# Multiplying by the row (1 + g2) on VectorE at the experts' output instead of in the combine stage

**Profiler page.** How to read it: one execution, slowest core, us unless ns; L and a number is a source line. 1 busy time by engine, 2 the same in 40 slices (tenths; PEclk the granted TensorE clock), 3 DMA queues, 4 the chain that set the end, 5 groups by cost and what they waited for, 6 DMA issues and landing times. The chain is left out here.

```text
span 1874.0 us, 25226 instructions
## 1 busy us (share of the span) xinstructions
PE 1583.0 (84%) x7206; PEld 1279.2 (68%) x7207; DVE 1150.6 (61%) x1404; ACT 798.0 (43%) x956; POOL 406.2 (22%) x339
## 2 busy tenths in 40 slices
PE   1999899998259788851899999999999999999563
PEld 1887688875048666641688888888888888887321
DVE  6564312123477999983547445886779665666498
ACT  2332300013434343322246445776678555565232
POOL 0001300012037556641111010110101110100295
PEclk9999888889579899965899999999999999999787
DMA  7673333311266566751549465997979776787495
GB/s 281 226 263 114 122 113 115 122 56 34 98 243 232 154 157 169 171 209 57 177 157 391 153 264 193 367 408 284 385 306 404 297 302 252 278 321 277 159 337 203
DMA packets 137533, 414.54 MB, mean 221 GB/s; under 512 B 14609, under 2 KB 39441, under 8 KB 134417
## 3 DMA queue, kind: packets, MB, share of 16 engines
q1 hardware_dynamic: 101280, 313.78, 46.6%
q0 software_dynamic: 18688, 58.77, 8.7%
q10 hardware_dynamic: 17520, 41.42, 5.7%
HBM read 338.68 MB, written 75.25 MB: 221 GB/s over the span
## 5 line engine op out<-in xcount | busy, mean ns | idle before, releaser
L1561 DVE TENSOR_TENSOR wx_lo<-stage,wx_hi 128x1024 fp32r<-128x1024 f32 x384 | 443.3, 1217 | 89.0 <-ACT wx_hi L1496 88.8
L1496 ACT ACTIVATE wx_hi<-stage 128x1024 fp32r<-128x1024 f32 x384 | 374.2, 1051 | 22.0 <-ACT yo L1510 22.0
L626 PE MATMUL h_ps<-u_hi,w_in_hi 128*128 128x512 f32 x384 | 159.3, 415 | 22.7 <-DVE u_lo L439 12.1
L1680 PE MATMUL gate_ps<-wx_hi,xe_hi 128*128 128x512 f32 x376 | 150.0, 399 | 7.1 <-DVE xe_lo L1566 4.9
L627 PE MATMUL h_ps<-u_lo,w_in_hi 128*128 128x512 f32 x384 | 154.6, 403 | 0.0
L1692 PE MATMUL y_ps<-wx_hi,h_hi 128*128 128x512 f32 x376 | 147.4, 392 | 8.3 <-DVE h_lo L1571 8.3
L628 PE MATMUL h_ps<-u_hi,w_in_lo 128*128 128x512 f32 x384 | 154.2, 401 | 0.0
L1680 PE MATMUL up_ps<-wx_hi,xe_hi 128*128 128x512 f32 x376 | 151.8, 404 | 2.5 <-DVE wx_lo L1561 2.5
L1682 PE MATMUL gate_ps<-wx_hi,xe_lo 128*128 128x512 f32 x376 | 148.2, 394 | 0.0
L1681 PE MATMUL gate_ps<-wx_lo,xe_hi 128*128 128x512 f32 x376 | 148.1, 394 | 0.0
L1682 PE MATMUL up_ps<-wx_hi,xe_lo 128*128 128x512 f32 x376 | 147.3, 392 | 0.0
(11 more groups left out here) (246 smaller groups left out, 3065.3 us busy)
## 6 DMA issues: line engine op xcount, KB each, us to landing
stage<-in_w_exp SPq DMA_DIRECT2D x384, 512.0 KB, 7.3
slots<-in_w_ada SPq DMA_DIRECT2D x48, 512.0 KB, 6.5
y_dram<-yo ACTq DMA_DIRECT2D x47, 512.0 KB, 6.6
slots<-in_conv_t SPq DMA_DIRECT2D x16, 1024.0 KB, 4.9
y_dram<-zero_i SPq DMA_DIRECT2D x8, 2048.0 KB, 15.4
w_raw<-in_w_in SPq DMA_DIRECT2D x24, 512.0 KB, 6.0
x_raw<-in_xT SPq DMA_DIRECT2D x8, 1024.0 KB, 6.6
mix_spill<-slots ACTq DMA_DIRECT2D x16, 512.0 KB, 3.4
```

The source lines that it names most:

```text
L626: nc.tensor.matmul(h_ps[n % NHB][:], h, u_hi[:, k, at], start=(k == 0), stop=False)
L1496: nc.scalar.activation(w_hi[:, i, :], stage[:, i, :], ACT.Copy).then_inc(hi_done[matrix], 1)
L1561: nc.vector.tensor_tensor(out=w_lo[:, i, :], in0=stage[:, i, :], in1=w_hi[:, i, :].bitcast(f32), op=ALU.subtract).then_inc(lo_done[matrix], 1)
L1680: nc.tensor.matmul(out, x_hi[:, k, :], w_hi[:, i, at], start=(k == 0), stop=False)
```

**Timings so far.**

- median of 3 runs: 1869.54 us (1864.46 to 1871.54)
- the profiled execution, its own time / its span: 1875.45 us / 1874.0 us
- busy over the span: TensorE / VectorE / ScalarE / GpSimd: 84% / 61% / 43% / 22%
- expert phase (from about 880 us to about 1745 us): VectorE `wx_lo` (x384): 443.3 us, 1217 ns each
- expert phase: ScalarE `wx_hi` (x384): 374.2 us, 1051 ns each
- expert phase: ScalarE waits for the down product before the copy out of PSUM (x47): 96.8 us
- combine phase: `f_ps` to the last store: about 1765 us to the end

**Computes.**

```python
def _grouped_moe(u, w_router, router_bias, wg, wu, wd):
    ...
    def expert_block(args):
        tok, e = args
        xb = x_pad[tok]
        h = jax.nn.silu(xb @ wg[e]) * (xb @ wu[e])
        return h @ wd[e]
    out = lax.map(expert_block, (buf_tok.reshape(NB, EXPERT_BLOCK), blk_e))
    out = out.reshape(P, D) * buf_w[:, None].astype(out.dtype)
    y = jnp.zeros((T + 1, D), out.dtype).at[buf_tok].add(out)[:T]
    return y.reshape(B, S, D)
...
        u2 = x * (1.0 + sc2) + sh2
        f = _grouped_moe(u2, w_router, router_bias, w_gate[l], w_up[l], w_down[l])
        x = _layer_norm(DEEPNORM_ALPHA * x + (1.0 + g2) * f, ln2_g[l], ln2_b[l])
```

**Change tried.** The row (1 + g2), which the combine phase used to build for itself, is built in the mix and router phase (a broadcast copy on VectorE, eight matmuls against the identity, a copy out of PSUM) and kept in SBUF to the end. In the expert phase the copy of each block's result out of PSUM moves from ScalarE (a plain copy) to VectorE (a multiplication by that row); ScalarE only issues the store, after VectorE is done. VectorE does it after the low parts of the up weights and before those of the down weights. In the combine phase the multiplication by the row falls away, and the residual is added straight from PSUM; the load of the norm's bias row moves from the end of the expert phase to the start of the combine phase.

```diff
--- before.py
+++ after.py
...
@@ -979,6 +979,8 @@
 
             dve.wait_ge(row_ps, 1)
             nc.vector.tensor_copy(g1_row[:], tr_ps[:]).then_inc(row_taken, 1)
+            nc.vector.tensor_copy(bc[0], mod[:, GT2 * KD:(GT2 + 1) * KD].rearrange("p (k a) -> p k a", a=1)
+                                  .broadcast_to([P, KD, P])).then_inc(bc_ready, 1)
             dve.wait_ge(row_taken, 1)
             for n in range(KD // 2):
                 pair = slice(2 * n, 2 * n + 2)
@@ -1001,6 +1003,8 @@
             link(nc.vector.tensor_tensor(out=b_u2[:], in0=tr_ps[:], in1=b_u2[:], op=ALU.add))
             settle()
             dve.sem_inc(row_taken, 1)
+            dve.wait_ge(row_ps, 4)
+            nc.vector.tensor_copy(g2_row[:], mm_ps[1][:]).then_inc(row_taken, 1)
             reset()
 
             def grouped(ap):
@@ -1288,7 +1292,12 @@
                 nc.tensor.matmul(pos_ps[:, 2, :], ones_b[:], mb[:, 1, :], start=False, stop=True).then_inc(pos_done, 1)
 
             step(0, 0)
-            pe.wait_ge(row_taken, 3)
+            pe.wait_ge(bc_ready, 4)
+            pe.wait_ge(row_taken, 2)
+            for k in range(KD):
+                ins = nc.tensor.matmul(mm_ps[1][:, k * P:(k + 1) * P], bc[0][:, k, :], ident[:], start=True, stop=True)
+            ins.then_inc(row_ps, 1)
+            pe.wait_ge(row_taken, 4)
             for t in range(1, 4):
                 step(t, t % 2)
             with pe.Fori(2, NT // 2) as q:
...
@@ -1454,8 +1463,7 @@
                 load(e - 1, DOWN)
             load(NE - 1, DOWN, known=True)
 
-            for dst, row in ((ln_g, ROW_G2), (ln_b, ROW_B2)):
-                sp.dma_start(dst[:], rows[row:row + 1, :].broadcast_to([P, D])).then_inc(s_rows, 16)
+            sp.dma_start(ln_g[:], rows[ROW_G2:ROW_G2 + 1, :].broadcast_to([P, D])).then_inc(s_rows, 16)
             for n in range(NBUF):
                 sp.dma_start(xa[n][:], x1_dram.rearrange("(t p) d -> t p d", p=P)[n]).then_inc(xa_in[n], 16)
 
@@ -1505,9 +1513,6 @@
 
             def store(b, half):
                 dst = y_t[bass.ds(b, 1)].rearrange("a p d -> (a p) d")
-                act.wait_ge(y_done, b + 1)
-                act.wait_ge(y_out[half], (b - half) * 8 + 16)
-                nc.scalar.activation(yo[half][:], y_ps[:], ACT.Copy).then_inc(yo_done, 1)
                 act.wait_ge(yo_done, b + 2)
                 act.dma_start(dst, yo[half][:]).then_inc(y_out[half], 16)
 
@@ -1569,6 +1574,11 @@
             def h_low(b):
                 dve.wait_ge(h_hi_done, b + 1)
                 nc.vector.tensor_tensor(out=h_lo[:], in0=hT_ps[:], in1=h_hi[:].bitcast(f32), op=ALU.subtract).then_inc(h_lo_done, 1)
+
+            def scale_y(b, half):
+                dve.wait_ge(y_done, b + 1)
+                dve.wait_ge(y_out[half], (b - half) * 8 + 16)
+                nc.vector.tensor_tensor(out=yo[half][:], in0=y_ps[:], in1=g2_row[:], op=ALU.mult).then_inc(yo_done, 1)
 
             nc.vector.memset(warm[:], 0.0).then_inc(s_warm, 1)
 
@@ -1641,11 +1651,16 @@
                 x_low(b + 1)
                 choose(dve, last, lambda: split_lo(e + 1, UP))
                 if last_before is not None:
+                    scale_y(b - 1, 1 - half)
                     choose(dve, last_before, lambda: split_lo(e, DOWN))
 
             split_lo(0, UP)
             split_lo(0, DOWN)
-            each_step(dve, step, lambda b, half, e_before: h_low(b - 1))
+            def tail(b, half, e_before):
+                h_low(b - 1)
+                scale_y(b - 1, 1 - half)
+
+            each_step(dve, step, tail)
 
 
             chained[0] = 0
@@ -1723,19 +1738,18 @@
             each_step(pe, step, tail, first_step=first_step, with_modes=False)
 
 
-def combine_phase(nc, persist, x1_dram, y_dram, out):
+def combine_phase(nc, persist, rows, x1_dram, y_dram, out):
 
     f32, i32 = mybir.dt.float32, mybir.dt.int32
     ALU, ACT, AX = mybir.AluOpType, mybir.ActivationFunctionType, mybir.AxisListType
-    ident, mod, paced = persist["ident"], persist["mod"], persist["paced"]
-    w_all, y_idx, ln_g, ln_b, s_rows, xa, xa_in = (persist[n] for n in ("w_all", "y_idx", "ln_g", "ln_b", "s_rows", "xa", "xa_in"))
+    ident = persist["ident"]
+    w_all, y_idx, ln_g, s_rows, xa, xa_in = (persist[n] for n in ("w_all", "y_idx", "ln_g", "s_rows", "xa", "xa_in"))
 
     ctx = ExitStack()
     with ctx:
         sb = lambda name, shape, dt=f32: ctx.enter_context(nc.sbuf_tensor(name, shape, dt))
         sem = lambda name: ctx.enter_context(nc.semaphore(name))
-        bc = sb("bc2", [P, KD, P])
-        g2_row = sb("g2_row", [P, D])
+        ln_b = sb("ln_b", [P, D])
         ya = [sb(f"ya{n}", [P, D]) for n in range(NBUF)]
         yb = [sb(f"yb{n}", [P, D]) for n in range(NBUF)]
         zo = [sb(f"zo{n}", [P, D]) for n in range(NBUF)]
@@ -1746,16 +1760,12 @@
         nmr = [sb(f"nmr2{n}", [P, 1]) for n in range(2)]
         eps_col = sb("eps2", [P, 1])
         diag = [[sb(f"diag{n}{j}", [P, P]) for j in range(2)] for n in range(NBUF)]
-        row_ps = ctx.enter_context(nc.psum_tensor("row_ps", [P, D], f32))
         f_ps = [ctx.enter_context(nc.psum_tensor(f"f_ps{n}", [P, D], f32)) for n in range(2)]
 
-        s_bc = sem("s_bc2")
-        s_row = sem("s_row2")
         ya_in = [sem(f"ya_in{n}") for n in range(NBUF)]
         yb_in = [sem(f"yb_in{n}") for n in range(NBUF)]
         diag_done = sem("diag_done")
         f_done = sem("f_done")
-        fg_done = sem("fg_done")
         z_done = sem("z_done2")
         stat_done = sem("stat_done2")
         root_done = sem("root_done2")
@@ -1772,6 +1782,7 @@
 
         @block.sync
         def _(sp):
+            sp.dma_start(ln_b[:], rows[ROW_B2:ROW_B2 + 1, :].broadcast_to([P, D])).then_inc(s_rows, 16)
             with sp.Fori(1, NT // NBUF) as r:
                 for n in range(NBUF):
                     src = x1_t[bass.ds(r * NBUF + n, 1)].rearrange("a p d -> (a p) d")
@@ -1782,6 +1793,8 @@
 
             n = t % NBUF
             pool.wait_ge(n_norm, t + 1)
+            if t == 0:
+                pool.wait_ge(s_rows, 32)
             nc.gpsimd.tensor_tensor(out=zo[n][:], in0=zo[n][:], in1=ln_g[:], op=ALU.mult).then_inc(n_half, 1)
 
         @block.gpsimd
@@ -1841,15 +1854,12 @@
                 dve.wait_ge(ch, chained[0])
 
             link(nc.vector.memset(eps_col[:], EPS))
-            nc.vector.tensor_copy(bc[:], mod[:, GT2 * KD:(GT2 + 1) * KD].rearrange("p (k a) -> p k a", a=1)
-                                  .broadcast_to([P, KD, P])).then_inc(s_bc, 1)
-            dve.wait_ge(s_row, 1)
-            link(nc.vector.tensor_copy(g2_row[:], row_ps[:]))
-            dve.wait_ge(s_rows, 32)
 
             def bias(t):
                 n = t % NBUF
                 dve.wait_ge(n_half, t + 1)
+                if t == 0:
+                    dve.wait_ge(s_rows, 32)
                 nc.vector.tensor_tensor(out=zo[n][:], in0=zo[n][:], in1=ln_b[:], op=ALU.add).then_inc(n_done, 1)
 
             for t in range(NT):
@@ -1857,10 +1867,8 @@
                 dve.wait_ge(f_done, t + 1)
                 if t >= NBUF:
                     dve.wait_ge(stored[n], 16 * (t // NBUF))
-                nc.vector.tensor_tensor(out=zo[n][:], in0=f_ps[t % 2][:], in1=g2_row[:], op=ALU.mult).then_inc(fg_done, 1)
-                dve.wait_ge(fg_done, t + 1)
                 dve.wait_ge(xa_in[n], 16 * (t // NBUF + 1))
-                nc.vector.tensor_tensor(out=zo[n][:], in0=zo[n][:], in1=xa[n][:], op=ALU.add).then_inc(z_done, 1)
+                nc.vector.tensor_tensor(out=zo[n][:], in0=f_ps[t % 2][:], in1=xa[n][:], op=ALU.add).then_inc(z_done, 1)
                 dve.wait_ge(z_done, t + 1)
                 for part in range(2):
                     nc.vector.bn_stats(stats[:, part, :], zo[n][:, part * 512:(part + 1) * 512]).then_inc(ch, 1)
@@ -1879,18 +1887,13 @@
 
         @block.tensor
         def _(pe):
-            pe.wait_ge(s_bc, 1)
-            for k in range(KD):
-                ins = nc.tensor.matmul(row_ps[:, k * P:(k + 1) * P], bc[:, k, :], ident[:], start=True, stop=True)
-            ins.then_inc(s_row, 1)
-
             for t in range(NT):
                 n = t % NBUF
                 pe.wait_ge(diag_done, t + 1)
                 pe.wait_ge(ya_in[n], 16 * (t // NBUF + 1))
                 pe.wait_ge(yb_in[n], 16 * (t // NBUF + 1))
                 if t >= 2:
-                    pe.wait_ge(fg_done, t - 1)
+                    pe.wait_ge(z_done, t - 1)
                 for part in range(2):
                     at = slice(part * 512, (part + 1) * 512)
                     nc.tensor.matmul(f_ps[t % 2][:, at], diag[n][0][:], ya[n][:, at], start=True, stop=False)
@@ -1918,16 +1921,16 @@
             front_phase(nc, persist, front, w_ada, cols, w_in, conv_t, xT, pool_w, mix_spill)
         persist |= {name: ctx.enter_context(nc.sbuf_tensor(name, shape, f32)) for name, shape in (
             ("m1_all", [P, NT, NE]), ("m2_all", [P, NT, NE]), ("w_all", [P, 2, NT]), ("idx_all", [P, 2, NT]),
```

(10 more changed lines are left out.)

**After the run.** Slower: a run takes 2.7% more time than it did.

The changed kernel took 1919.46 us (median of 4 runs, 1917.4 to 1922.61) beside 1870.54 us for the kernel before: a ratio of 1.0269, 95% interval 1.0241 to 1.0297. The profiled execution took 1917.4 us with a span of 1915.9 us.

What follows compares the result with a forecast made beforehand. The prediction took VectorE and TensorE to run at the same pace in the expert phase, and GpSimd to be full too in the combine phase. Terms: +20 (expert) + 4 (mix) - 9 (combine) = +15 us, so 1885 us, range 1869 to 1899.

Steps and rivals of the forecast that it cites:

- Is VectorE full?: Expert phase: VectorE runs at TensorE's pace, its eight up and down pieces starting 17.6 us apart, with no gap inside their 9.2 us.
- The pace of a step: Expert phase, new expert after new expert: TensorE needs 17.7 us, VectorE as much; the change costs VectorE about 3 us.
- The term that failed: Expert phase: some 17 steps in runs of one to four, each run's first paid from slack; +20 us, between 7 and 28.
- the lower end of 7 us: Expert phase: low end of the 20 us estimate, at 1.2 us a step; slack takes nearly all of the loss.
- The mix phase: Mix phase: after its first tile TensorE waits for eight small matmuls, a 1.2 us copy and a low part; about 4 us.
- The combine phase: Combine phase: VectorE loses 1.22 us in 16 tiles, but GpSimd is full; 0.2 us a gather tile, 1.2 to 2.5 in last four; -9 us.
- The other side: Expert slack takes nearly all (+7), gathers no longer held up (-22): 1859 us; faster by over 0.5% given 0.08.

**Why the prediction missed: the handoff in the expert phase cost 47 us, not 20.**

**The cause, outright.** The prediction said 1885 us (1869 to 1899); the kernel took 1919.46 us, 49 us more than before. The loss is a chain VectorE to ScalarE to VectorE in the expert phase, which got 47.4 us longer (903.9 instead of 856.5 us). The multiplication by (1 + g2) was put on VectorE between the low parts of the up weights and those of the down weights, and ScalarE, which used to copy the result out of PSUM itself, had to wait for it before it could issue the store and round the down weights that VectorE needs next. With ScalarE's two duties in the other order (round first, then wait for VectorE and store), and all of VectorE's added work kept, the kernel took 1864.93 us instead of 1919.46 us, and was no slower than the kernel before (ratio 0.9972, 0.996 to 0.9984).

**Work and wait are not additive.** Four kernels that share the changed mix and combine phases differ in the expert phase alone:

| | ScalarE rounds the down weights without waiting for VectorE | ScalarE waits for VectorE first |
|---|---|---|
| VectorE does not multiply, or one column only | 1863.96 us (no multiplication, ScalarE copies) | 1882.89 us (one column) |
| VectorE multiplies 128x1024 | 1864.93 us | 1919.46 us |

Where ScalarE's rounding waited for it, the 1.2 us of work on each of 47 blocks cost 36.6 us. Where it did not, the kernels with and without the work are 1.0 us apart, which is within the spread of either (1861.81 to 1868.91 and 1862.45 to 1867.13 us). The wait with nearly no work in it cost 18.9 us. The upper left kernel is not a pure member of the table, as ScalarE copies the result there itself before it rounds. "Is VectorE full?" was therefore the wrong question to price the work by; the question is whether the work lies in a cycle of waits as long as the step.

**The pace of a step.** A hard step is one in which a new expert follows a new expert, so that VectorE has eight up and down pieces in it. The prediction said that VectorE and TensorE both need 17.6 to 17.7 us for it, and that VectorE would lose about 3 us in each. That held: 20.6 to 20.8 us from one `h_lo` (the low part of the hidden values, which the down product needs) to the next inside a run of such steps in the changed kernel (21.8 us where the loop turns), 1.22 us of multiplication and a wait of 1.78 us for ScalarE's first high part. With one column multiplied the step took 19.5 to 19.7 us, with the reordered ScalarE 17.8 to 18.5 us in the run of such steps around 1240 us.

**The term that failed: 20 us for the expert phase.** The prediction counted 17 hard steps, let the first of every run of them go free, and put 20 us (7 to 28) on the phase. The phase got 47.4 us longer. The traces show 19 hard steps, in eight runs (of two, four, three, four, two, one, two and one). The first step of a run was not free, either. Before the change TensorE began the down product 2.3 us after `h_lo` was ready (1.5 us at every fourth step, where the loop turns), less than the 3 us that such a step loses. From VectorE's and TensorE's timelines of the kernel before:

```profile
1242.12 0.69 DVE L1571 TENSOR_TENSOR h_lo<-hT_ps,h_hi 128x512 fp32r<-128x512 f32 x1 [1.54 <-issue]
```

```profile
1245.07 0.39 PE L1692 MATMUL y_ps<-wx_hi,h_hi 128*128 128x512 f32 x1
```

The lag of the changed kernel behind the old one, read at the starts of `xe_lo` (the low part of a block's input, made once a step), grew by 9.9, 6.8 and 9.8 us over the runs of four, three and four steps, by 2.5, 3.9 and 3.7 us over the runs of two, and by 0.1 and 2.0 us over the runs of one: 38.6 us, as much as 19 steps at 3.0 us less 2.3 us once a run would give (an estimate from the rows above). The 27 us by which the term missed are then, as an estimate, 6 us for two steps not counted, 6 us for first steps that were not free, 7 us because 20 is less than what the rule gives for 17 steps in eight runs (nine steps at 3 us, 27 us; no reason was given, and the lower end of 7 us "at 1.2 us a step" does not come out of nine steps either, which would be 11), and 9 us that lie outside these runs.

**The clock, a term that was missing.** About 9 of the 47 us lie outside these runs. Behind some of TensorE's longer waits for `h_lo`, 1.82 us ended at 1259.73 us and 2.99 us ended at 1378.45 us among them (but not behind 2.99 us ended at 1456.35 us), its granted clock was at the lower level (1.2 instead of 2.4 GHz) for a while, in five places of the expert phase where the kernel before has none; the shortfalls read from 5 us stretches add up to 8.5 us. That is an upper bound for what it cost, as some of it lies under VectorE's chain, and no run separates it. It rose and fell with the waits: with one column multiplied one place was left, behind a wait of 1.92 us, the only one there of more than 1 us but for that at the last block; with the reordered ScalarE, where TensorE waited so long at the last block alone, there was none.

**What makes a step longer than its instructions.** VectorE's gap ahead of `h_lo` is not a fixed cost. In the kernel before, in the changed one and in the one with one column, `h_lo` begins 3.4 to 3.5 us after the last high part of the down weights is ready in the steps that end with the down pieces (4.6 us at every fourth step, where the loop turns), whether VectorE had been waiting or had work queued: 1255.52 to 1258.90 us in the changed kernel, 1221.17 to 1224.53 us in the one before, where the low parts themselves ended 1.0 us ahead of `h_lo`. A delay of ScalarE's rounding is thus passed on in full. With the reordered ScalarE the last high part was ready 4.2 us before the low parts ended (1239.51 and 1243.7 us), and the gap shrank to 0.65 us, now ended by another of ScalarE's results. ScalarE shows such a gap itself there: its wait for VectorE's multiplication comes last, and its next step began 3.56 us after the issue of the store had ended (1239.67 to 1243.23 us), where in the changed kernel it began 0.13 us after the last rounding (1255.52 to 1255.65 us). That the gap is the reading of the next step's table entries and its branches, which wait until the last high part is there, fits the code but was not tried by itself. The Trainium skill, "Advanced Engine Details and Errata", section "Sequencer and Instruction Queues", gives the engine a queue, 8 instructions deep on VectorE, and says that further engine instructions can be read and queued while a control instruction executes. The shrinking gap fits that, but no run tests it. The section's figures for a single branch, about 0.05 and 0.11 us, are far below the 3.4 us seen here; how many branches and table reads lie in the gap was not counted.

**The mix phase.** The prediction put 4 us on building the row behind the first tile; it was 5.1 us in the two traces. The phase varies, from 372.5 to 375.8 us in the five profiled executions that have it as changed, so 3.0 to 6.4 us more than the one trace before. The eight matmuls took 1.95 us and TensorE then stood 2.54 us for the copy and the low part behind it, 4.5 us together, and started its second tile with matmuls 0.43 us apart, at the lower clock.

**The combine phase.** The prediction gave back 9 us, not the 16 times 1.22 us which VectorE saves, because GpSimd is full as well. It was 9.9 us: 3.3 us less over the tiles with gathers and 7.7 us less over the last four intervals, 1.1 us more ahead of the first gain. With gathers a tile went from 5.88 to 5.72 us, since the bias now waits about 1.0 us for GpSimd's gain; without them it went from 7.11 to 4.61 us; with the gain cut to one column the tile fell to 4.60 us and the phase got 8.5 us shorter. The first gather of a tile takes 1.95 us where it is issued while the bias, with both inputs in SBUF, runs on VectorE, and the second, issued after the bias, 0.94 us. The one first gather of this trace that was issued just before the bias (at 1872.01 us, the bias at 1872.08 us) took 0.97 us. The Trainium skill, "GPSIMD Engine Reference", section "Key points", states that GpSimd shares its SBUF interfaces with VectorE and that it contends there with VectorE instructions that have two SBUF inputs; the trace agrees, 1.95 against 0.94 us.

**The other side.** The prediction's strongest way to a faster kernel had the slack in the expert phase take nearly everything and the gathers no longer held up, 1859 us. Neither came about in the changed kernel, where the first gathers still took 1.95 us. With the reordered ScalarE nothing was lost in the expert phase, which took 853.6 us.

**What to carry to other kernels.**

When a duty moves to another engine, look first at who now waits for it and what that waiter does next for the engine that took it over. Here the chain from one engine to another and back was paid in every hard step once the slack of 2.3 us was used up, although the engines were busy for only 61% and 39% of the span. Let the waiting engine do all that does not depend on the duty before it waits; two lines in another order were worth 54.5 us here. And read slack as a number from the trace, when a result is ready against when it is used, in the longest run of hard steps and not in the mean step.

**What the runs showed of the hardware that was not expected.**

- 1.2 us of VectorE's work in each of 47 blocks cost nothing that can be told from the spread (1864.93 against 1863.96 us), although VectorE's step had seemed full: the gap ahead of the next step shrank from 1.6 to 0.65 us once the last awaited high part came early.
- Waits of TensorE of only 1.8 to 3.0 us were followed by a fall of the granted clock to 1.2 GHz in five places, and equal ones were not. Behind 1.82 us of idle time that ended at 1259.73 us the stretch from 1260 to 1265 us had a mean clock of 0.66, and behind 2.99 us that ended at 1378.45 us it fell as well; behind 1.98 us that ended at 1356.67 us and 2.99 us that ended at 1456.35 us it did not.
- A gather's issue on GpSimd took 1.95 us where VectorE's addition of two SBUF tiles was already running (with the addition out of PSUM following it), and 0.94 us beside its addition of a PSUM and an SBUF tile alone.
